# One wide PV matmul per key tile into a transposed accumulator, with a copy and four transposes at the end of each accumulation

### What does this kernel compute?

```python
def hybrid_mixer(h, w_in, w_out, ...):
    u = h @ w_in
    ...
    # MoBA, per head and query chunk: softmax over the selected blocks and the own block
    p = jax.nn.softmax(logits, axis=-1).astype(v_own.dtype)
    ...
    o_m = (jnp.einsum('hqkb,hqkbd->hqd', p_sel, v_sel)
           + jnp.einsum('hqb,hbd->hqd', p[..., KM * MOBA_BLOCK:], v_own))
    ...
    # NSA: compressed, selected, window
    o_c = jnp.einsum('gjqt,gtd->gjqd', p_c.astype(vcb.dtype), vcb)
    imp = jnp.einsum('gjqt,tn->gqn', p_c, M)          # chooses the selected blocks
    ...
    o_s = jnp.einsum('gjqnb,gqnbd->gjqd', p_s, vsb)
    ...
    o_w = jnp.einsum('gjqk,gkd->gjqd', p_w, vwb)
    o_n = g[..., 0:1] * o_c + g[..., 1:2] * o_s + g[..., 2:3] * o_w
    y = jnp.concatenate([o_m * jax.nn.silu(zm), o_n * jax.nn.silu(zn)], axis=-1)
    return y @ w_out
```

### What does the change do?

The roles in the PV matmul are exchanged: V is the weights (65 or 97 columns) and all of `PT` streams as up to 512 columns, so a key tile needs one matmul in place of up to four. It adds to a `PJ` bank, 65 (97) partitions by 512 queries in float32. When the accumulation is complete, `acc_to_tok` copies it to SBUF on VectorE and transposes it in four pieces of 128 columns on TensorE, in float32, to the `OA` bank; the epilogues then read `OA` as before.

```diff
+        OS = [sb("OS%d" % i, [128, 512], F32) for i in range(2)]
+        bOS = [Buf("OS0"), Buf("OS1")]
+        os_i = [0]
...
+        def acc_to_tok(acc, bacc, nrow, oav, boa):
+            os_, bos = nxt(OS, bOS, os_i)
+            op("dve", lambda: nc.vector.tensor_copy(out=os_[0:nrow, :], in_=acc[0:nrow, :]), reads=[bacc], writes=[bos])
+            for j in range(4):
+                op("pe", lambda j=j: nc.tensor.transpose(out=oav[:, j, :], in_=os_[0:nrow, j * 128:(j + 1) * 128],
+                                                         identity=identf[0:nrow, 0:nrow]),
+                   reads=[bos, bC], writes=[boa])
...
             def emit_rest(t, sc, bsc):
                 pt, bpt = exp_tile(sc, bsc, t["rows"], t["c0"], t["c1"])
-                for (out, lo, hi, rhs, st, sp, rds, boa) in t["pv"]:
-                    mm(out, pt[0:t["rows"], lo:hi], rhs, start=st, stop=sp, reads=[bpt] + rds, writes=[boa], skip=True)
+                (acc, lhsT_v, st, sp, rds, bacc) = t["pv"]
+                mm(acc, lhsT_v, pt[0:t["rows"], t["c0"]:t["c1"]], start=st, stop=sp, reads=[bpt] + rds, writes=[bacc])
                 if t.get("after") is not None:
                     t["after"]()
...
 # MoBA
-                def epi(c=c, oav=oav, boa=boa):
+                acc, bacc = nxt(PJ, bPJ, pj_i)
+
+                def epi(c=c, oav=oav, boa=boa, acc=acc, bacc=bacc):
+                    acc_to_tok(acc, bacc, 65, oav, boa)
...
-                    pv = []
-                    for j2 in range(j0, 4):
-                        pv.append((oav[:, j2, :], j2 * 128, (j2 + 1) * 128, VA[:, kt, :], (kt == 0 and j2 == 0),
-                                   (kt == 4 * c + j2), [bVA], boa))
+                    pv = (acc[0:65, c0:512], VA[:, kt, :], (kt == 0), (kt == nkt - 1), [bVA], bacc)
...
# compressed branch (window and selected in the same way, with 65 rows)
+                acc, bacc = nxt(PJ, bPJ, pj_i)
+
+                def epiA(tt=tt, oav=oav, boa=boa, acc=acc, bacc=bacc):
+                    acc_to_tok(acc, bacc, 97, oav, boa)
                     branch_epilogue(oav, boa, tt, 0, True, False)
...
-                pv = [(oav[:, j, :], j * 128, (j + 1) * 128, VCA[0:127, :], (j == 0), True, [bVCA], boa) for j in range(4)]
+                pv = (acc[0:97, 0:512], VCA[0:127, :], True, True, [bVCA], bacc)
```

More of the change, by code:

```diff
@@ L689, in nsa_group @@
                 oav = oa[:, 0:388].rearrange("p (j c) -> p j c", c=97)
-                def epiA(tt=tt, oav=oav, boa=boa):
+                acc, bacc = nxt(PJ, bPJ, pj_i)
+                def epiA(tt=tt, oav=oav, boa=boa, acc=acc, bacc=bacc):
+                    acc_to_tok(acc, bacc, 97, oav, boa)
                     branch_epilogue(oav, boa, tt, 0, True, False)
@@ L723, in nsa_group, with epiW @@
                 kts = [kt for kt in range(tt - 4, tt + 1) if kt >= 0]
-                def epiW(tt=tt, oav=oav, boa=boa):
+                acc, bacc = nxt(PJ, bPJ, pj_i)
+                def epiW(tt=tt, oav=oav, boa=boa, acc=acc, bacc=bacc):
+                    acc_to_tok(acc, bacc, 65, oav, boa)
                     branch_epilogue(oav, boa, tt, 2, False, False)
@@ L732, in nsa_group @@
                         smm.append((ident[:, :], extra[:, :], [bC]))
-                    pv = [(oav[:, j, :], j * 128, (j + 1) * 128, VSW[:, kt, 1, :], (kt == kts[0] and j == 0),
-                           (kt == kts[-1]), [bVSW], boa) for j in range(4)]
+                    pv = (acc[0:65, 0:512], VSW[:, kt, 1, :], (kt == kts[0]), (kt == kts[-1]), [bVSW], bacc)
                     tiles.append(dict(rows=128, c0=0, c1=512, s=smm, pv=pv, after=epiW if kt == kts[-1] else None))
@@ L761, in nsa_group, with epiS @@
                 oav = oa[:, 0:260].rearrange("p (j c) -> p j c", c=65)
-                def epiS(tt=tt, oav=oav, boa=boa):
+                acc, bacc = nxt(PJ, bPJ, pj_i)
+                def epiS(tt=tt, oav=oav, boa=boa, acc=acc, bacc=bacc):
+                    acc_to_tok(acc, bacc, 65, oav, boa)
                     branch_epilogue(oav, boa, tt, 1, False, True)
@@ L769, in nsa_group @@
                         smm.append((ident[:, :], TRIC4[:, :], [bC]))
-                    pv = [(oav[:, j, :], j * 128, (j + 1) * 128, VSW[:, kt, 0, :], (kt == 0 and j == 0), (kt == tt),
-                           [bVSW], boa) for j in range(4)]
+                    pv = (acc[0:65, 0:512], VSW[:, kt, 0, :], (kt == 0), (kt == tt), [bVSW], bacc)
                     tiles.append(dict(rows=128, c0=0, c1=512, s=smm, pv=pv, after=epiS if kt == tt else None))
```

### What does the profiler show before the change?

One profiled execution on the slowest core, in us unless ns is written; L12 is line 12 of the kernel. 1 busy time (PEld: TensorE's weight loads), 2 busy tenths in 40 slices (PEclk: granted clock), 3 DMA queues, 4 the chain that ended last, 5 costly groups with the idle time before them and its releaser, 6 DMA issues.

```text
span 11003.6 us, 154348 instructions; the slowest of 8 cores (10934.8 to 11003.6 us)
## 1 busy us (share of the span) xinstructions
PE 7662.4 (70%) x58272; PEld 4140.3 (38%) x58816; DVE 3818.1 (35%) x13426; ACT 4594.4 (42%) x9570; POOL 786.6 (7%) x607
## 2 busy tenths in 40 slices
PE   4487764877558774687747877378863878748786
PEld 4254332533235331453314433144331544324432
DVE  0134422344223441224423244133441344323442
ACT  0343444444344552435533355343453435434344
POOL 0000010000200002000010000100001000110001
PEclk9988876888679886877768787588875888768887
DMA  2200021000210002100020000201012000120002
GB/s 78 66 21 22 11 71 52 29 11 11 86 41 25 15 11 94 34 21 15 20 91 27 21 15 26 88 25 30 11 37 79 21 26 11 55 65 21 22 11 73
DMA packets 254123, 408.86 MB, mean 37 GB/s; under 512 B 13260, under 2 KB 202700, under 8 KB 252288
## 3 DMA queue, kind: packets, MB, share of 16 engines
q1 hardware_dynamic: 253376, 398.94, 11.3%
HBM read 331.79 MB, written 67.11 MB: 36 GB/s over the span
## 4 chain that ended last, share of the span: by engine, by line
PE 60%; DVE 19%; ACT 8%; issue 5%; DMA 4%; POOL 3%; DVEq 0%; ACTq 0%; SPq 0%; POOLq 0%
PE PJ L388 35%; PE SC L388 12%; PE OA L388 11%; DVE OC L671 3%; DVE IMP L695 2%; DVE OT L820 2%; ACT HT L451 2%; DVE HT L446 2%; DVE MB L538 1%; ACT QAn L751 1%; ACT JUNK L427 1%; DVE KMf L524 1%; ACT XN L436 1%; DMA WST<-w_out 1%; ACT PT L474 1%
## 5 line engine op out<-in xcount | busy, mean ns | idle before, releaser
L474 ACT ACTIVATE PT<-SC 128x512 bf16<-128x512 f32 x6112 | 2962.2, 596 | 908.9 <-PE SC L388 738.4
L388 PE MATMUL PJ<-QAn,YT 128*128 128x512 bf16 x1984 | 776.3, 572 | 502.6 <-DVE YT L796 414.6
L388 PE MATMUL OA<-VSW,PT 128*128 128x65 bf16 x13184 | 990.0, 199 | 185.1 <-DVE IMP L695 92.7
L388 PE MATMUL PJ<-HT,WBm 128*64 128x512 bf16 x4096 | 930.4, 390 | 190.3 <-POOL WBm L377 190.3
L388 PEld LDWEIGHTS OA<-VSW,PT 128*128 128x128 bf16 x13184 | 667.1, 100 | 1046.2 <-ACT PT L474 647.1
L388 PE MATMUL SC<-QA,KA 100*128 100x512 bf16 (+3 forms) x2560 | 943.7, 386 | 14.1 <-issue 14.1
L388 PE MATMUL PJ<-HT,WBn 128*64 128x512 bf16 x4096 | 948.6, 396 | 1.0 <-ACT QAn L465 0.8
L388 PE MATMUL SC<-QAn,KAs 100*128 100x512 bf16 x2176 | 850.8, 394 | 44.3 <-ACT QAn L751 40.8
L440 PE MATMUL TP<-ident,XN 128*128 128x128 bf16 x1024 | 132.4, 311 | 929.8 <-ACT XN L436 929.8
L388 PE MATMUL OA<-VA,PT 128*128 128x65 bf16 x8704 | 729.0, 201 | 51.3 <-ACT PT L474 41.4
L388 PEld LDWEIGHTS PJ<-HT,WBm 128*64 128x64 bf16 x4096 | 456.0, 113 | 637.7 <-issue 190.2
(11 more groups left out here) (139 smaller groups left out, 9243.8 us busy)
## 6 DMA issues: line engine op xcount, KB each, us to landing
WST<-w_in SPq DMA_DIRECT2D x112, 1024.0 KB, 5.4
XT<-x SPq DMA_DIRECT2D x128, 512.0 KB, 4.1
y<-OT SPq DMA_DIRECT2D x128, 512.0 KB
XT<-y SPq DMA_DIRECT2D x128, 512.0 KB, 4.1
WST<-w_out SPq DMA_DIRECT2D x32, 1024.0 KB, 5.1
WST<-w_ada SPq DMA_DIRECT2D x24, 1024.0 KB, 5.2
WST<-w_in SPq DMA_DIRECT2D x16, 560.0 KB, 4.0
WST<-wc1k SPq DMA_DIRECT2D x8, 512.0 KB
```

The lines of the kernel that those rows point to most:

```text
L388: op("pe", lambda: nc.tensor.matmul(out, lhsT, rhs, start=start, stop=stop, skip_group_check=skip), reads=reads, writes=writes)
L474: op("act", lambda: nc.scalar.activation(out=pt[0:rows, c0:c1], in_=sc[0:rows, c0:c1], func=AF.Exp), reads=[bsc], writes=[bpt])
```

### What were the times without the change?

| | |
|---|---|
| time, median of 2 runs | 11011.86 us (10995.42 to 11028.29) |
| time of the profiled execution | 11004.65 us |
| its span (slowest core) | 11003.6 us |
| spans of the 8 cores | 10934.8 to 11003.6 us |
| mean granted clock of the cores | 0.794 to 0.801 |
| TensorE matmul busy | 7662.4 us (70%), 58272 instructions |
| TensorE weight load busy | 4140.3 us (38%), 58816 instructions |
| VectorE busy | 3818.1 us (35%) |
| ScalarE busy | 4594.4 us (42%) |
| GpSimd busy | 786.6 us (7%) |
| chain that ended last | PE 60%, DVE 19%, ACT 8%, issue 5%, DMA 4%, POOL 3% |

### What was expected?

ScalarE was taken to bound attention and VectorE the compressed branch; accumulation ends add +1,075 us in MoBA, window and selected and +510 us in compressed, +1,585 us together, giving about 12,600 us, range 11,950 to 13,350.

### What happened to the run time?

The kernel now needs 14.3% more time.

| | before | after |
|---|---|---|
| time, median (range, runs) | 10978.43 us (10936.68 to 11028.29, 10) | 12536.23 us (12502.71 to 12664.78, 11) |
| ratio | 1 | 1.1434, 95% interval 1.1401 to 1.1466 |
| span of the slowest core in the profiled execution | 11003.6 us | 12534.6 us |

The change makes the kernel 14.3% slower, 1,558 us. Some executions of every kernel ran with a lower granted clock on one half of the cores or on both and took up to 4% longer, so ratios are taken over the others alone, and stages are compared on cores with like clocks.

The account below looks back on a forecast made before the run.

Parts of the forecast that it names:

- the wait that the change puts at the end of every accumulation: At 1,024 accumulation ends TensorE must wait for VectorE's 65x512 float32 copy, sized by a 0.68 us eviction.
- ScalarE, not TensorE, sets the pace of the attention: In runs of attention tiles exponentials stand back to back, 0.495 us a tile; one wide PV matmul removes nothing.
- each end leaves a gap of 1.4 us on ScalarE at 768 ends: MoBA, window and selected: about 2.5 us between exponentials three apart, two queued ones covering 1.0; +1,075 us.
- the four transposes: At each accumulation end, four float32 transposes at 0.22 us apiece take 0.6 to 1.0 us, entered as 0.8.
- The rest of that way: At an accumulation end: wide PV 0.4, copy 0.7, score matmul 0.4 and hand-overs 0.2 us.
- the compressed branch pays for copy and round trip in series: VectorE-bound branch, 3.11 us between epilogues: copy and TensorE round trip add about 2.0 us x 256, +510 us.
- idle TensorE would lower the granted clock in the attention: Longer TensorE idle stretches may bring the clock to 0.5 for more of the attention, widening the range upwards.
- The way to the other side: If weight loads bind half-clock attention, a quarter of 6,112 tiles save 0.2 us each: 10,700 us; over 2% faster 0.04.

### Why was the prediction right?

The kernel took 12,536 us; 12,600 was forecast, with 11,950 to 13,350 as the range. The main cause is the wait that the change puts at the end of every accumulation: TensorE, which runs in order, stands still until VectorE has copied the accumulator, and the next score matmul stands behind it. With the same copies and transposes but no wait between them the kernel took 11,415 us in the profiled execution, so the wait alone is about 1,120 of the 1,558 us. That mechanism was forecast; that the number came within 64 us is in part luck, since errors of both signs cancel.

- **That ScalarE, not TensorE, sets the pace of the attention, so that fewer PV matmuls save nothing.** Right. With the wide matmul alone (no copy, no transposes) the kernel was 1.3% slower than before (interval 0.6 to 1.9%), not faster. Between two exponentials inside an accumulation at full clock it is 0.478 us with either form. The forecast counted zero; it is about 140 us. The likely reason is that 512 streamed columns replace 4 x 65: where masked tiles add score matmuls TensorE runs out of slack (a window accumulation of five tiles takes 2.74 us for 2.53), and at half clock too (MoBA's first four tiles take 2.51 us for 2.15). No run changed the number of columns by itself.
- **That each end leaves a gap of 1.4 us on ScalarE at 768 ends, +1,075 us.** The forecast put 2.5 us on the way from one exponential to the one three later and let two queued exponentials cover 1.0; that leaves 1.5, not 1.4. The traces, cut into stages, gave +1,150 us (MoBA 397, window 376, selected 377), so the sum held, but through errors that cancel. The gap at the end of a long accumulation at full clock is 1.04 us; the wait alone, with transposes that do not wait set against the changed kernel, is 1.00 us there. The mis-sized term is the four transposes: 0.8 us was put in from the spacing of other float32 matmuls, and they hold TensorE for 0.30 us at full clock. The rest of that way (wide PV 0.44, copy and hand-over 0.74, score matmul and hand-over 0.48 us) was forecast at 1.7 and measured 1.66 us. In the other direction the wide matmul's own cost was left out, and so were dearer ends. The dearest is the first end of a MoBA head: the accumulation behind it, much of it at half clock, took 2.3 us longer than before, the next one 1.1. With all of them the average end costs 1.47 to 1.55 us.
- **That the compressed branch pays for copy and round trip in series, about 2.0 us a tile, +510 us.** Right in kind, 1.66 us and +426 us by the trace. A tile went from 3.11 to 4.81 us early in the branch: 0.69 us of copy and 1.00 us in which VectorE waits for the transposes. Without the wait for the copy the branch took 1,084 us against 937 before and 1,363 after.
- **That idle TensorE would lower the granted clock in the attention.** In part. Over whole stages it is little: from 0.92 to 0.89 in MoBA, from 0.96 to 0.92 in the selected branch; the mean of the slowest core went from 0.794 to 0.788. But it gathers in two places: in the second accumulation of the MoBA heads the clock fell from 0.88 to 0.73, and in the first eight of the selected branch from 0.88 to 0.77. With transposes that do not wait it was 0.88 and 0.87. How much of the loss there is owed to the clock was not measured by itself.
- **The way to the other side, that half-clock stretches are bound by four weight loads.** It did not come: no stage became shorter with the wide matmul alone, and MoBA's first accumulation, at half clock, became longer.

The order of the work is what can be mended: with the transposes and the epilogue issued two tiles later, and all the work still done, the kernel took 11,817 us, 8.0% over the kernel before (6.4 to 9.5%). That leaves the 0.69 us of the copy where VectorE sets the pace, the wide matmul, the short accumulations, and ends that have no later tiles to hide behind (1.3 us after each MoBA head). How far scores are issued ahead was not varied.

### What carries over to other kernels?

Before trading many small matmuls for one large one, look at which engine's instructions stand back to back; if it is not TensorE, fewer matmuls buy nothing. A step that goes from TensorE to VectorE and back to TensorE costs its whole latency wherever it is issued in line, so count it at every end of an accumulation against the lookahead (here two exponentials, 1.0 us, against 2.0 us from the last PV matmul to the next exponential), and issue its second half a few tiles later. That helps only where tiles are left to hide it behind: with short accumulations and at the last end of a run the cost stays. When an engine's busy time grows by 702 us, ask where that engine sets the pace: with the copies added to the wide matmul, the one branch that VectorE bounds grew by 144 us and the others by next to nothing.

### What did the runs show of the hardware?

- Four float32 transposes of 65x128 hold TensorE for 0.30 us at full clock (from the start of the first at 1291.97 to that of the next score matmul at 1292.27 us in the changed kernel's timeline), and 0.25 us when they do not wait for the copy. A float32 matmul of 4 columns with 128 columns of weights had taken 0.22 us each in the kernel before (167.1 us busy, 768 of them). A price for float32 from one kind of matmul is not good for the other.
- Two matmuls of 512 columns follow one another by 0.22 us at full clock, as the starts show (start us, duration us; the selected branch after the change):

```profile
1290.09 0.38 PE L391 MATMUL SC<-QAn,KAs 100*128 100x512 bf16 x1
...
1290.31 0.38 PE L391 MATMUL PJ<-PT,VSW 128*65 128x512 bf16 x1
1290.31 0.10 PEld L391 LDWEIGHTS SC<-QAn,KAs 100*128 100x128 bf16 x1
1290.53 0.38 PE L391 MATMUL SC<-QAn,KAs 100*128 100x512 bf16 x1
```

  The Trainium skill, page "TensorE: Matmul & The Clock Gate", section "Wait — 56ns, not 53.3ns?", gives 215.7 ns from start to start for 512 columns at the higher clock, and the trace agrees. So the 0.38 us of a row is a latency, and 0.22 us is the price.
- In the changed kernel ScalarE's gap of 1.04 us repeats at the ends of long accumulations. The Trainium skill, page "Perfetto Trace Analysis", section "Optimization Strategy", says that the same gap repeating on the engine that should be saturated can mean too few SBUF or PSUM buffers. Here the runs show another cause: with the same buffers the gap goes when the transposes do not wait for the copy.
- One VectorE instruction that otherwise takes 0.16 us took 1.06 us, and ended as a GpSimd cast ended (1082.82 + 1.89 = 1084.71 against 1083.66 + 1.06 = 1084.72):

```profile
1082.82 1.89 POOL L380 CAST WBn<-WST 128x2048 bf16<-128x2048 f32 x1 [5.83 <-DMA WST<-w_in]
...
1083.66 1.06 DVE L677 TENSOR_TENSOR AC<-RS,GT 128x4 f32<-128x4 f32 x1
```

  The Trainium skill, page "SBUF — State Buffer", section "🔬 SBUF: two separate sides", says that a VectorE instruction with two SBUF inputs and a GpSimd one that reads SBUF take a shared port pair in turn, each for its whole length. This row agrees with it; no run took the cast away.
